# Expert weights in a ring of 21 places of 8 KB a partition

**Profiler page.** One profiled execution on the slowest core, in us unless ns is written; L12 is line 12 of the kernel. 1 busy time (PEld: TensorE's weight loads), 2 busy tenths in 40 slices (PEclk: granted clock), 3 DMA queues, 4 the chain that ended last, 5 costly groups with the idle time before them and its releaser, 6 DMA issues.

```text
span 939.6 us, 20123 instructions
## 1 busy us (share of the span) xinstructions
PE 786.0 (84%) x7481; PEld 600.4 (64%) x7482; DVE 471.9 (50%) x818; ACT 338.1 (36%) x509; POOL 54.8 (6%) x145
## 2 busy tenths in 40 slices
PE   8999999899999999999999997975575566776554
PEld 7999789678888887979989754543232333343222
DVE  4664787757786853776895633341221212232123
ACT  7443666453543436655873411211010101010112
POOL 4000000000000000020130000000000000000000
PEclk9999999999999999999999998998887979898797
DMA  7876332648989745562447979999999999999995
GB/s 236 290 277 220 111 107 75 224 147 317 342 298 333 264 151 205 160 216 91 136 152 284 424 270 420 420 422 421 422 423 421 423 420 422 423 421 423 421 423 214
DMA packets 97523, 278.78 MB, mean 297 GB/s; under 512 B 9375, under 2 KB 69194, under 8 KB 80074
## 3 DMA queue, kind: packets, MB, share of 16 engines
q1 hardware_dynamic: 97194, 277.95, 77.2%
q10 hardware_dynamic: 288, 0.27, 0.1%
HBM read 277.15 MB, written 1.05 MB: 296 GB/s over the span
## 4 chain that ended last, share of the span: by engine, by line
PE 57%; DMA 14%; SPq 12%; DVE 8%; ACT 5%; issue 4%; DVEq 0%; ACTq 0%; POOL 0%; POOLq 0%
SPq L861 10%; PE bank L2170 8%; DMA Whi<-in_w_up 6%; PE bank L385 5%; PE bank L387 5%; PE bank L386 5%; PE bank L2192 4%; PE bank L1808 4%; PE bank L1810 4%; PE bank L1809 4%; DMA projR<-in_w_up 3%; DMA Wlo<-in_w_up 3%; DMA Wlo<-in_w_gate_up 2%; DVE Whi_r L327 1%; PE acc L1834 1%
## 5 line engine op out<-in xcount | busy, mean ns | idle before, releaser
L385 PE MATMUL bank<-R_r,Whi_r 128*128 128x256 f32 x448 | 128.9, 288 | 3.0 <-DVE Whi_r L2233 2.6
L386 PE MATMUL bank<-R_r,Whi_r 128*128 128x256 f32 x448 | 126.9, 283 | 0.0
L3023 DVE TENSOR_TENSOR V<-V,bank 64x256 f32<-64x256 f32 x34 | 14.4, 424 | 216.0 <-ACT V L1530 216.0
L387 PE MATMUL bank<-R_r,Whi_r 128*128 128x256 f32 x368 | 104.3, 283 | 0.0
L385 PEld LDWEIGHTS bank<-R_r,Whi_r 128*128 128x128 f32 x448 | 86.0, 192 | 6.4 <-DVE Whi_r L2233 3.2
L1530 ACT ACTIVATE V<-bank 64x256 f32<-64x256 f32 x34 | 12.8, 375 | 204.7 <-PE bank L2170 204.7
L386 PEld LDWEIGHTS bank<-R_r,Whi_r 128*128 128x128 f32 x448 | 86.0, 192 | 0.1
L2170 PE MATMUL bank<-Whi,S 128*32 128x256 f32 x832 | 59.4, 450 | 30.9 <-DMA Whi<-in_w_up 30.6
L318 ACT ACTIVATE Whi_r<-Wlo 128x1024 fp32r<-128x1024 f32 x62 | 62.1, 1051 | 56.2 <-PE bank L387 53.7
L2170 PE MATMUL bank<-w_gate,S 128*32 128x256 f32 x352 | 52.2, 461 | 33.9 <-DMA projR<-in_w_up 33.9
L327 DVE TENSOR_TENSOR Whi_r<-Wlo,Whi_r 128x1024 fp32r<-128x1024 f32 x48 | 58.0, 1250 | 31.6 <-ACT Whi_r L318 31.6
(11 more groups left out here) (520 smaller groups left out, 1601.3 us busy)
## 6 DMA issues: line engine op xcount, KB each, us to landing
Wlo<-in_w_down SPq DMA_DIRECT2D x29, 1024.0 KB, 20.4
Wlo<-in_w_in SPq DMA_DIRECT2D x24, 1024.0 KB, 5.3
Wlo<-in_w_gate_up SPq DMA_DIRECT2D x22, 1024.0 KB, 7.7
Whi<-in_w_down SPq DMA_DIRECT2D x20, 1024.0 KB, 25.3
R<-in_w_down SPq DMA_DIRECT2D x18, 1024.0 KB, 25.4
Wlo<-in_w_ada SPq DMA_DIRECT2D x14, 1024.0 KB, 9.1
Whi<-in_w_gate SPq DMA_DIRECT2D x10, 1280.0 KB, 24.2
Whi<-in_w_up SPq DMA_DIRECT2D x10, 1280.0 KB, 26.9
```

What stands on the lines that cost most here:

```text
L385: pe.matmul(o, w_hi[:, c], tile(x_hi, k), start=start, stop=False, skip_group_check=True)
L386: pe.matmul(o, w_hi[:, c], tile(x_lo, k), start=False, stop=False, skip_group_check=True)
L387: return pe.matmul(o, w_lo[:, c], tile(x_hi, k), start=False, stop=(k == KT - 1), skip_group_check=True)
```

**Starting point.**

| what | value |
|---|---|
| time, median of 3 | 945.34 us (943.08 to 945.34) |
| span of the profiled execution | 939.6 us |
| TensorE matmuls busy | 786.0 us, 84% of the span |
| VectorE busy | 471.9 us, 50% |
| ScalarE busy | 338.1 us, 36% |
| GpSimd busy | 54.8 us, 6% |
| read from and written to device memory | 277.15 MB and 1.05 MB |
| DMA engines' busy share, 40 slices in tenths | 7876332648989745562447979999999999999995 |
| TensorE's busy share, 40 slices in tenths | 8999999899999999999999997975575566776554 |

**Computes.**

```python
def hierarchical_moe(h, w_coarse, b_coarse, w_fine, b_fine, w_gate, w_up, w_down):
    ...
    coarse_logits = (xf @ w_coarse).astype(f32) + b_coarse.astype(f32)
    coarse_p = jax.nn.softmax(coarse_logits, axis=-1)
    grp = jnp.argmax(coarse_logits, axis=-1).astype(jnp.int32)
    ...
    top_p, top_i = lax.top_k(jax.nn.softmax(fine_logits, axis=-1), TOP_K)
    weights = p_grp * top_p / jnp.sum(top_p, axis=-1, keepdims=True)
    experts = grp[:, None] * EXPERTS_PER_GROUP + top_i.astype(jnp.int32)
    ...
    def run_block(args):
        tok, e = args
        xb = xf[tok]
        hid = jax.nn.silu(xb @ w_gate[e]) * (xb @ w_up[e])
        return hid @ w_down[e]
    ...

def second_block(...):
    ...
        mix = jnp.concatenate([lru_out, gla_out], axis=-1) @ w_out[l]
        x = x + gt1 * mix

        h2 = rms_norm(x, g_ffn[l]) * (1 + sc2) + sh2
        x = x + gt2 * hierarchical_moe(h2, w_coarse[l], b_coarse[l], w_fine[l], b_fine[l],
                                       w_gate[l], w_up[l], w_down[l])
    return rms_norm(x, g_final)
```

**Patch.** The three sets become a ring of 21 places of 8 KB a partition (1 MB each). An expert takes six of them, in the order gate and up for rows 0 to 3 of each partition's eight, gate and up for rows 4 to 7, and the two halves of the down weights. The place of a part is its running number modulo 21, so that the pattern repeats after seven experts, and the loops take seven experts a turn. Three places come from storage that the expert stage did not use for weights before: the mixer's output `mixin`, and 16 KB a partition of a new tensor `extra`, for which the DMA scratch is cut to 256. The loads ahead of the table now go up to the third part of the fourth expert, and its other three follow the table. The table keeps the first four experts whatever their counts. TensorE waits for the second pair of gate and up parts at the fifth k-tile instead of the sixth, while `gu_half` stays at the sixth. Semaphores of finished stages are used again for the fourteen pairs of landings.

```diff
@@ -52,8 +52,11 @@
     SLOTS = TOPK * T
     WIN = 32
     NWIN = T // WIN
-    NBUF = 3
-    NO = -(-NE // NBUF) * NBUF
+    RING = 21
+    PARTS = 6
+    TURN = 7
+    FIRST = 4
+    NO = -(-NE // TURN) * TURN
     CH = 2048
     assert (T, D, DE, NE) == (256, 1024, 512, 32) and HW == 512
...
@@ -97,6 +100,14 @@
             done += n
+
+        landed = [(f"ada_full{n}", 1) for n in (2, 3, 4, 5, 10, 11, 0, 1)]
+        landed += [("x_in", 1), ("p_in", 1), ("gain_in", 1), ("gate_full", D_FF // 256),
+                   ("up_full", D_FF // 256), ("down_full", D_FF // 256), ("ada_raw0", KT), ("ada_raw1", KT)]
+        halves = [f"{name}{par}_{h}" for par in range(TURN) for name in ("gu_full", "wd_full")
+                  for h in range(2)]
+        for name, (early, loads) in zip(halves[-len(landed):], landed):
+            shared[name] = (early, 16 * loads)
         FREE = {"act": ["proj1_out0", "proj1_out1", "wout1_out0", "wout1_out1"],
                 "dve": ["hid_ready"],
...
@@ -173,8 +184,6 @@
         slot_r.append(projR_r[:, 0:CH])
         xs_low = projR
         R24, R24_r = with_float32r("R24", [P, 3 * KT * T])
-        w3_gate = nc.alloc_sbuf_tensor_at("w3_gate", [P, 2 * KT * T], F32,
-                                          offset=nc.sbuf_base - KT * T * 4)
         hT = sb("hT", [P, KT * T])
         mixin = sb("mixin", [P, KT * T])
         G4 = sb("G4", [P, HT * T])
...
@@ -581,6 +590,7 @@
         rs = vrow[:, 96:P]
         NV5 = 5
         tbl = sb("tbl", [1, NV5 * NO + 1], I32)
+        extra = sb("extra", [P, 2 * CH])
         EID, START, COUNT, NW_AT, WB_AT = (i * NO for i in range(NV5))
         iot = p_tok
         iotg = brow[:, 0:TT * NE]
...
@@ -633,9 +643,21 @@
         sil, hid = V4[2 * WIN:P, 0:256], V4[2 * WIN:P, 256:512]
         hidw = V4[:, 256:512]
         hidT, yb = SV4[:, 0:P], SV4[:, P:P + 256]
-        WSZ = KT * DE
-        Wx = [[w[:, i * WSZ:(i + 1) * WSZ] for i in range(3)] for w in (Whi, Wlo)]
-        Wx += [[w3_gate[:, :], projR[:, 3072:3072 + WSZ], R24[:, 0:WSZ]]]
+
+
+        WG0, WU0, WG1, WU1, WD0, WD1 = range(PARTS)
+        HK = KT // 2
+        ring = [slot[6], slot[7], slot[0], slot[1], slot[10], slot[4]]
+        ring += [projR[:, 3072:3072 + CH], projR[:, 3072 + CH:3072 + 2 * CH], mixin[:, :],
+                 extra[:, 0:CH], extra[:, CH:2 * CH], slot[8]]
+        ring += [slot[9], slot[11], slot[2], slot[3], slot[5], R24[:, 2 * CH:3 * CH]]
+        ring += [hT[:, :], R24[:, 0:CH], R24[:, CH:2 * CH]]
+        assert len(ring) == RING and TURN * PARTS % RING == 0
+
+        def ring_part(par, part):
+
+            return ring[(par * PARTS + part) % RING]
+
         MAXWIN = NE + SLOTS // WIN
...
@@ -844,64 +866,78 @@
                           ).then_inc(sem("rw_in"), 16)
             sp.dma_start(bcf[:, 0:NG], d["b_coarse_2"]).then_inc(sem("rw_in"), 16)
             sp.dma_start(bcf[:, NG:NL], d["b_fine_2"]).then_inc(sem("rw_in"), 16)
+            def expert_load(e, par, *parts):
+
+                for part in parts:
+                    h = int(part in (WG1, WU1, WD1))
+                    if part in (WD0, WD1):
+                        w = d["w_down_2"][0][bass.ds(e, 1)]
+                        rows = w.rearrange("a (h p c) n -> p (a h) (c n)", h=2, c=2)[:, h:h + 1, :]
+                        full = f"wd_full{par}_{h}"
+                    else:
+                        w = d["w_gate_2" if part in (WG0, WG1) else "w_up_2"][0][bass.ds(e, 1)]
+                        rows = w.rearrange("a (p k) n -> p a (k n)", p=P)[:, :, h * HK * DE:(h + 1) * HK * DE]
+                        full = f"gu_full{par}_{h}"
+                    sp.dma_start(ring_part(par, part).rearrange("p (a n) -> p a n", a=1), rows
+                                 ).then_inc(sem(full), 16)
+
+            expert_load(1, 1, WU1, WD0)
             sp_rest(sp, wout2)
-
-
-            def expert_part(name, e, par, halves=(0, 1)):
-                at, w = {"wg": (0, "w_gate_2"), "wu": (1, "w_up_2"), "wd": (2, "w_down_2")}[name]
-                w = d[w][0][bass.ds(e, 1)]
-                for h in halves:
-                    if name == "wd":
-                        rows = w.rearrange("a (h p c) n -> p (a h) (c n)", h=2, c=2)[:, h:h + 1, :]
-                        place, full = Wx[par][at][:, h * 2 * D:(h + 1) * 2 * D], f"wd_full{par}_{h}"
-                    else:
-                        c = slice(h * 5 * DE, (5, KT)[h] * DE)
-                        rows = w.rearrange("a (p k) n -> p a (k n)", p=P)[:, :, c]
-                        place, full = Wx[par][at][:, c], f"gu_full{par}_{h}"
-                    sp.dma_start(place.rearrange("p (a n) -> p a n", a=1), rows).then_inc(sem(full), 16)
             for j in range(2):
                 sp.wait_ge(*upto(f"proj2_done{j}", IN2_FULL // 512))
-            expert_part("wg", 0, 0)
-            expert_part("wg", 1, 1)
+            expert_load(0, 0, WG0, WU0, WG1, WU1, WD0, WD1)
             sp.wait_ge(*upto("mix2_ready", 3))
-            expert_part("wu", 2, 2)
+            expert_load(1, 1, WG0, WU0)
+            sp.wait_ge(*upto("wout2_src_lo", 4))
+            expert_load(1, 1, WG1)
             for j in range(2):
                 sp.wait_ge(*upto(f"wout2_done{j}", 2))
-            expert_part("wu", 0, 0)
-            expert_part("wd", 0, 0)
+            expert_load(1, 1, WD1)
+            expert_load(2, 2, WG0, WU0)
             sp.wait_ge(*upto("pp_done", 2))
-            expert_part("wu", 1, 1)
-            expert_part("wd", 1, 1)
+            expert_load(2, 2, WG1, WU1, WD0)
             sp.wait_ge(*upto("og_rows"))
             sp.dma_start(gfin[:, :], d["g_final_2"].partition_broadcast(P)
                          ).then_inc(sem("gfin_in"), 16)
             sp.wait_ge(*upto("nffn2_ss"))
+            expert_load(2, 2, WD1)
             sp.wait_ge(*upto("xtok_done", 4))
-            expert_part("wg", 2, 2)
+            expert_load(3, 3, WG0)
             sp.wait_ge(*upto("xs_done", KT))
-            expert_part("wd", 2, 2)
+            expert_load(3, 3, WU0, WG1)
             sp.wait_ge(*upto("tbl_ready"))
+            def windows_before(i, par):
+                return sp.value_load(tbl[0:1, bass.ds(i * TURN + (WB_AT + par), 1)],
+                                     min_val=0, max_val=MAXWIN)
+
+            def behind_three(number, par, seen):
+
+                sp.wait_ge(*upto("gu_half", seen))
+                expert_load(number, par, WU1, WD0)
+                sp.wait_ge(*upto("gu_done", seen))
+                expert_load(number, par, WD1)
+
             def expert(i, par):
-                windows = sp.value_load(tbl[0:1, bass.ds(i * NBUF + (NW_AT + par), 1)],
+                windows = sp.value_load(tbl[0:1, bass.ds(i * TURN + (NW_AT + par), 1)],
                                         min_val=0, max_val=NWIN)
                 with sp.If(windows > 0):
-                    number = sp.value_load(tbl[0:1, bass.ds(i * NBUF + (EID + par), 1)],
+                    number = sp.value_load(tbl[0:1, bass.ds(i * TURN + (EID + par), 1)],
                                            min_val=0, max_val=NE - 1)
-                    used = sp.value_load(tbl[0:1, bass.ds(i * NBUF + (WB_AT + par - NBUF + 1), 1)],
-                                         min_val=0, max_val=MAXWIN)
-                    for h in range(2):
-                        sp.wait_ge(*upto("gu_done" if h else "gu_half", used))
-                        expert_part("wg", number, par, (h,))
-                        expert_part("wu", number, par, (h,))
-                    sp.wait_ge(*upto("yw_done", used))
-                    expert_part("wd", number, par)
-                    if par < NBUF - 1:
+                    seen = windows_before(i, par - 3)
+                    sp.wait_ge(*upto("gu_done", seen))
+                    expert_load(number, par, WG0)
+                    sp.wait_ge(*upto("yw_done", seen))
+                    expert_load(number, par, WU0, WG1)
+                    behind_three(number, par, windows_before(i, par - 2))
+                    if par < TURN - 1:
                         expert(i, par + 1)
-            with sp.Fori(1, NO // NBUF) as i:
+            behind_three(3, 3, windows_before(0, 1))
+            expert(0, FIRST)
+            with sp.Fori(1, NO // TURN) as i:
                 expert(i, 0)
             for t in range(TT):
...
@@ -998,7 +1034,7 @@
             pool.wait_ge(*upto("moe_const", P // WIN + 1))
             pool.memset(kept, 0.0).then_inc(sem("kept_zero"), 1)
             pool.wait_ge(*upto("kept_zero"))
-            pool.memset(kept[0:NBUF, :], 1.0).then_inc(sem("moe_const"), 1)
+            pool.memset(kept[0:FIRST, :], 1.0).then_inc(sem("moe_const"), 1)
             pool.wait_ge(*upto("osb_done", 2))
             pool.memset(S4[:, :], 0.0).then_inc(sem("gs4_zero"), 1)
...
@@ -2147,7 +2183,19 @@
             pe_now, pe_seen = expert_registers(pe)
             def expert(i, par):
-                gate, up, down = Wx[par]
+
+
```

(49 more changed lines are left out.)

**Outcome.** The edit cost 1.0% of the run time.

The changed kernel takes 953.96 us (median of 4, 952.29 to 954.66) against 944.63 us before (median of 4, 943.08 to 945.34): 1.0101 times as long, 95% interval 1.0088 to 1.0115. It is slower by 9.3 us, where 8 us less was forecast.

A forecast was written before the change was run, and what follows sets the result against it. The prediction took the DMA queue to bound the kernel where the change acts. It summed 7.5 us for three places fewer and 0.5 us at the end to -8.0 us: 937.3 us, range 933.5 to 942.0.

The forecast's parts named there:

- the DMA queue bounds the stage of the experts: Expert stage, 560 us almost to the end: DMA engines never free; 3 places fewer to load, 3 x 2.49 = 7.5 us.
- the queue's idle time from 505 us on closes: First DMA hole, before the second output projection is done: 11 MB instead of 6 may go out ahead, closing it.
- the queue's idle time around 545 us stays: Second DMA hole, 545 to about 551 us: its end does not move; 21 places full instead of 18, 7.5 us gained.
- a finer split of the last expert's loads brings 0.5 us: At the end: TensorE starts the last expert's first half earlier, taking 0.5 us off the tail after the last byte.
- The way to the other side that was named: Expert table: if expert 3 has no tokens, 6 MB more load, 14.9 us less 8 gained, about 952 us; slower 0.10.

**Why the prediction was wrong.**

**The main cause.** The change slows the kernel because it makes the loop over the experts longer, seven experts a turn in place of three. TensorE then fetches its code again in every turn and waits for it. The kernel before, with its own buffers, loads and waits, and only its loops unrolled over six experts a turn, took 967.68 us against 943.58 us, so the longer loop does it without the ring; what the ring of 21 places costs or brings by itself no run isolates. With about half the code for each expert, three and six a turn took the same (968.46 and 966.98 us), so it is the amount of code and not the number of experts a turn. Between 600 and 900 us the traces count 0 instruction blocks fetched on one queue before, 45 after, 45 with six a turn and 3 with six a turn of the small code. TensorE's idle time in which the profile shows nothing that it waits for ("issue") is 12.1 us between 560 and 940 us before and 101.0 us after. The queue's name doesn't say whose code a block is, but the waits do: in 27 of the 35 such waits after 540 us (95.0 of 106.1 us) a fetch on that queue ends, 1.2 to 2.4 us ahead of TensorE's next matmul. Where the same idle time comes from small loops (three experts a turn with half the code), none of 28 waits has such an end in it.

**That the DMA queue bounds the stage of the experts, so that 3 places fewer to load are 7.5 us fewer at the end.** True of the kernel before, where TensorE waited 88.3 us for gate and up weights between 560 and 940 us and was busy 66 of the 100 us from 800 on. This is the step that failed: it was taken to hold for the changed kernel too, without a look at what the diff does to the engine that had only a third of its time to spare. The waits for code, with the slower clock behind them, took all of it. After the change it waits for no weights, and SyncE waits 128.1 us for places that TensorE gives back, against 28.6 us before, so new loads are issued at TensorE's pace. The DMA engines still show no gap up to 900 us (share 1.01), since enough loads are under way; it is the products at the end that come late.

**Where the 9.3 us lie.** The profiled executions, 939.6 and 952.1 us long, differ by 12.5 us. The first expert's products begin 1.1 us later (538.81 and 537.68 us; the lag is there at 480 us already). The last down product ends at 938.53 us and not at 928.95: 9.6 us, those 1.1 among them. And where the kernel before goes straight on, TensorE then waits 2.99 us ("issue", a fetch among it) for the code behind the loop, before the last combination.

```profile
936.62 1.91 PE bank L2238 x32
...
939.50 2.99 issue
942.49 1.25 PE acc L2177 x15
```

**The clock made it dearer.** Behind most waits for code TensorE's clock is low. The 32 matmuls of the down product at 674.43 us take 3.57 us at a granted clock of 0.50, those at 837.09 us 1.86 us at 1.00: the lower and the higher level of the clock (1.2 and 2.4 GHz). The granted clock between 600 and 900 us is 0.86 before and 0.80 after. The Trainium skill ("TensorE: Matmul & The Clock Gate", section "What's actually happening") says that an idle TensorE falls back to 1.2 GHz and that activity releases it; the trace agrees, with waits of 2.9 to 7.1 us ahead of the slow stretches.

**That the queue's idle time from 505 us on closes**, since 11 MB and not 6 may be loaded ahead of the second output projection's end. Right: the DMA share from 505 to 510 us went from 0.04 to 1.01.

**That the queue's idle time around 545 us stays, with 21 places full and not 18, and that these three are worth 7.5 us.** Right in its mechanism and a little large: at 600 us the changed kernel had moved 2.7 MB more, 6.4 us. Part was lost in new idle time of the queue ahead of the table of experts (share 0.45 from 535 to 540 us, where it was 1.01). None of it reached the end. From 600 to 900 us the queue ran at 418 and not 422 GB/s, which gives back 1.2 MB of the 2.7, and the rest lay in weights that were ready for an engine that was late.

**That a finer split of the last expert's loads brings 0.5 us.** Not seen. TensorE came to the last expert at 930.70 us, when its last gate and up part had landed (930.03 us), and to its down product at 936.62 us, when the last down part had (935.00 us). But the margin was thin, and the loads themselves ended late: before, the last part had landed at 927.24 us. From about 918 us on only part of the DMA engines were busy. Before, then after:

```profile
920.00:922.00 2.00, 2.00 (x24) 0.95 (x20) 0.00 (x0) 0.00 (x0) 0.00 (x0) 0.50 1.03 425
```

```profile
920.00:922.00 2.00, 1.63 (x30) 0.67 (x22) 0.00 (x0) 0.30 (x1) 0.51 (x2) 1.00 0.57 233
```

So it isn't shown that the whole lead would have reached the end had TensorE been on time.

**The way to the other side that was named**, a fourth expert kept in the table with no tokens, 14.9 us for its load: not what happened. Both kernels moved 277.95 MB and computed the same windows. The slower end was held possible for a wrong reason, and that its 952 us lie near the measured 953.96 us is chance.

**How the code is fetched.** The 82 fetches on one queue moved 1.34 MB, 16.3 KB each, and the three jumps back to the head of the loop of seven cost 7.06, 6.96 and 4.89 us. The Trainium skill ("Runtime: NRT & Kernel Launch", section "Instruction fetch mechanics") has each engine's instructions refilled in 16 KiB blocks by DMA, and a taken branch to code that isn't held waiting for such a fetch. The trace agrees with both. The same section of the Trainium skill calls the cost of crossing a block mostly hidden and says that there is no instruction cache; here the measurements decide otherwise. With the DMA engines full (share 1.01) the waits with a fetch in them cost 1.7 to 4.4 us in the middle of an expert, and a loop of three experts ran 300 us with no fetch at all, so its code stayed.

**What to carry to other kernels.**

Unrolling a loop further is a change of its own, and it belongs in the sum beside the buffers it serves: see whether the trace of before has instruction fetches inside the loop, and if it has none, ask what a body twice as long will do, above all where the DMA engines are full. Look at the slack of the engine that doesn't bind: a third of TensorE's time here hid the loads of weights and was not enough for waits on code. A ring whose pattern repeats only after seven experts buys its half expert of depth with a loop more than twice as long. A ring of 24 such places would repeat after four; that wasn't tried.

**What the runs showed of the hardware that was not expected.**

- A small loop with tests over windows that don't exist costs TensorE 4.0 us an expert (107.8 us of "issue" between 560 and 955 us in the kernel with one copy and three a turn), as dear as the fetches: 968.46 us.
- The number of blocks fetched doesn't follow the amount of code alone. The changed kernel with one copy of the window's code in a small loop fetched 12 between 600 and 900 us, and the one with a single straight copy, which is less code still, 26. The waits don't follow the number either: the 12 came with waits of 10.41, 10.25 and 9.60 us at the heads of the turns, the 26 with none over 6.4 us. What decides what is kept stays open.
- Fetches take next to none of the queue's bandwidth: in the changed kernel q8 and q14 together moved 0.89 MB between 600 and 900 us, and the loss is in the waits. The data queue's rate fell by 1% (422 to 418 GB/s for all queues together).
- Where many blocks are fetched, weights land out of order. Of two weight loads issued one after the other from 600 to 910 us, the later landed over 1 us ahead of the earlier 24 times in the changed kernel and 14 times in the kernel before with six experts a turn (45 fetches each), by up to 5.0 us. In the kernel before, and in the three kernels with one copy of the window's code, that happened never. With 26 fetches (the changed kernel with one window an expert) it did not happen either, so that the fetches are the cause isn't shown.
